# Modulation partition sums: 32x32-block transposed sums on VectorE and a folded matmul per set, in place of one-column matmuls

### What does this kernel compute?

```python
def layer(x, c, ...):                                   # twice
    mod = (jax.nn.silu(c) @ w_ada + b_ada).reshape(B, N_MOD, 1, D)     # w_ada: 1024 x 9216 per layer
    h = rmsnorm(x, norm_g[0]) * (1 + mod[:, 1]) + mod[:, 0]
    x = x + 0.5 * mod[:, 2] * swiglu(h, w_up1, w_down1)                # 1024 x 5632, 2816 x 1024
    h = rmsnorm(x, norm_g[1]) * (1 + mod[:, 4]) + mod[:, 3]
    z = h @ w_in                                                       # 1024 x 4608
    ...                                                                # pooling and retention branches
    x = x + mod[:, 5] * (merged @ w_o)
    h = rmsnorm(x, norm_g[2]) * (1 + mod[:, 7]) + mod[:, 6]
    x = x + 0.5 * mod[:, 8] * swiglu(h, w_up2, w_down2)
```

### Which lines change?

After a chunk's fourth quarter, VectorE runs one `tensor_reduce` with a transpose of 32x32 blocks over the chunk's `ada_acc` (2 sequences by 512 columns). It sums over the 32 partitions of each block and leaves in `mod_part` 16 numbers per sequence, on each of the 128 partitions: partition 32b + i has the part of partition quarter b for column 32j + i. TensorE no longer runs the eight one-column matmuls per chunk. It works only at chunks 3 and 5 of a set: four accumulating matmuls whose stationary operand is a window of a new constant (an identity of 32, repeated down the four quarters, between zeros), and whose moving operand is the strided `mod_part` of four or two chunks. Together they add up the quarters and put the columns on their partitions. `ada_acc` is now freed by the reduction (`parts_ready`) and no longer by TensorE (`mods_summed`).

```diff
--- before.py
+++ after.py
@@ -52,7 +52,8 @@
 K_ZETAS = K_ZETA + HEADS * JB
 K_GBLK = K_ZETAS + HEADS
 K_INV = K_GBLK + HEADS
-K_ALL = K_INV + GROUPS * 16
+K_FOLD = K_INV + GROUPS * 16
+K_ALL = K_FOLD + 7 * 32
 
 
 RING = 3
@@ -133,6 +134,7 @@
         c_silu = sb("c_silu", [2 * KD])
         c_by = sb("c_by", [KD, 2])
         mod_s = sb("mod_s", [24, 2])
+        mod_part = sb("mod_part", [CHUNKS, 2, 16])
         coef = sb("coef", [SETS, 3, KD, 2])
         s_old = sb("s_old", [HEADS, DK])
         s_new = [sb(f"s_new{p}", [2, DK]) for p in range(2)]
@@ -195,6 +197,7 @@
         ada_landed = [sem(f"ada_landed{n}") for n in range(RING)]
         ada_used = sem("ada_used")
         mods_summed = sem("mods_summed")
+        parts_ready = sem("parts_ready")
         c_ready = sem("c_ready")
         ones_ok = sem("ones_ok")
         acc_ready = [sem(f"acc_ready{p}") for p in range(2)]
@@ -469,8 +472,8 @@
 
         @block.tensor
         def _(pe):
-            unit, ada, pair0, pair1, squares, h0, h1, u_t, tails, yp_t, mask_t, y_t, gn_t, side_t, layers, \
-                seconds, added, heads, kz_t = tallies(19)
+            unit, pair0, pair1, squares, h0, h1, u_t, tails, yp_t, mask_t, y_t, gn_t, side_t, layers, \
+                seconds, added, heads, kz_t, chunks = tallies(19)
             pairs, hs = (pair0, pair1), (h0, h1)
 
             mm = pe.matmul
@@ -551,15 +554,23 @@
                 n, behind = divmod(place - LATE - 3, 4)
                 if behind or not 0 <= n < len(todo):
                     return
-                ada.step(4)
-                pe.wait_ge(ada_used, ada.at())
-                c = todo[n][1]
-                for g in range(2):
-                    for b in range(4):
-                        last = mm(mod_cols(c // CHUNKS, (c % CHUNKS) * 4 + b, 1)[:, 0, g:g + 1],
-                                  ada_acc[n % 2][:, g, b * P:(b + 1) * P], const[:, K_ONE:K_ONE + 1],
-                                  start=True, stop=True)
+                chunks.step()
+                s, c = divmod(todo[n][1], CHUNKS)
+                if c not in (3, 5):
+                    return
+                c0 = 0 if c == 3 else 4
+                if not mods_begun[0]:
+                    mods_begun[0] = 1
+                    pe.wait_ge(const_in, 16)
+                pe.wait_ge(parts_ready, chunks.at())
+                blocks = mod_part[:, c0:c + 1, :, :].rearrange("p c g (b a) -> p a c b g", a=4)
+                for a in range(4):
+                    last = mm(mod_cols(s, 4 * c0, 4 * (c + 1 - c0)).rearrange("p (c b) g -> p c b g", b=4),
+                              const[:, K_FOLD + 96 - 32 * a:K_FOLD + 224 - 32 * a], blocks[:, a],
+                              start=(a == 0), stop=(a == 3))
                 last.then_inc(mods_summed, 1)
+
+            mods_begun = [0]
 
             def direct_rows(c):
 
@@ -582,7 +593,6 @@
                     last = pe.matmul(mod_cols(0, j, 1)[:, 0, :], mod_row[0:2, j // 4, (j % 4) * P:(j % 4 + 1) * P],
                                      ident[0:2, 0:2], is_transpose=True, start=True, stop=True)
                 last.then_inc(rows_turned, 1)
-                ada.step(DIRECT)
 
             def column_sum(part, *hfs):
 
@@ -1179,7 +1189,7 @@
         @block.vector
         def _(dve):
             unit, ada, pair0, pair1, norms, h_t, odd_t, rounded_t, u_t, swap_t, tails, mask_t, sc_t, y_t, \
-                heads, sq_t, sums_t, gated_t, steps, chunk = tallies(20)
+                heads, sq_t, sums_t, gated_t, steps, chunk, sums = tallies(21)
             pairs = (pair0, pair1)
             groups, = tallies(1)
 
@@ -1222,7 +1232,7 @@
                 slot, to = ada.n % RING, ada_acc[n % 2]
                 dve.wait_ge(ada_landed[slot], 16 * (ada.n // RING + 1 - (DIRECT - slot + RING - 1) // RING))
                 if kp == 0 and chunk.n >= 2:
-                    dve.wait_ge(mods_summed, chunk.at(-1))
+                    dve.wait_ge(parts_ready, chunk.at(-1))
                 if kp:
                     dve.wait_ge(ada_used, ada.n)
                 for e in range(2):
@@ -1242,12 +1252,18 @@
                 ada.step()
                 if kp == 3:
                     chunk.step()
+                    dve.wait_ge(ada_used, ada.at())
+                    c = todo[n][1] % CHUNKS
+                    dve.tensor_reduce(mod_part[:, c, :, :].rearrange("p g j -> p (g j)"),
+                                      to[:, :, :].rearrange("p g (j i) -> p (g j) i", i=32),
+                                      mybir.AxisListType.X, ALU.add, apply_transpose=True).then_inc(parts_ready, 1)
                     filled(*todo[n])
 
             def filled(layer, c):
 
                 if c % CHUNKS in (3, 5):
-                    sets_due.append((layer, c // CHUNKS, c % CHUNKS, chunk.n))
+                    sums.step()
+                    sets_due.append((layer, c // CHUNKS, c % CHUNKS, sums.at()))
 
             sets_due = []
 
@@ -1277,8 +1293,8 @@
 
             def coefficients():
 
-                layer, s, c, chunks = sets_due.pop(0)
-                dve.wait_ge(mods_summed, chunks)
+                layer, s, c, summed = sets_due.pop(0)
+                dve.wait_ge(mods_summed, summed)
                 if c == 3:
                     shift_scale(s, layer)
                 else:
@@ -1664,6 +1680,7 @@
     for g, w in enumerate(WINDOWS):
         out[:, K_INV + 16 * g:K_INV + 16 * (g + 1)] = 1.0 / np.minimum(w, np.arange(16) + 1.0)
     out[:, K_EPS] = EPS
+    out[np.arange(P), K_FOLD + 96 + np.arange(P) % 32] = 1.0
     return out
 
 
```

### Where does the old version spend its time?

One profiled execution on the slowest core, in us unless ns is written; L12 is line 12 of the kernel. 1 busy time (PEld: TensorE's weight loads), 2 busy tenths in 40 slices (PEclk: granted clock), 3 DMA queues, 4 the chain that ended last, 5 costly groups with the idle time before them and its releaser, 6 DMA issues.

```text
span 2532.9 us, 42480 instructions
## 1 busy us (share of the span) xinstructions
PE 2451.6 (97%) x18917; PEld 2383.3 (94%) x18917; DVE 1400.1 (55%) x2298; ACT 669.2 (26%) x918; POOL 230.7 (9%) x242
## 2 busy tenths in 40 slices
PE   7999999899999899999999999998999998999998
PEld 3999999898899899999989999998989998999997
DVE  3776775553743677563367667736455446433333
ACT  3311122433422331122242112124233224212222
POOL 1110110200100211000021101011010002000001
PEclk9999999999999999999999999999999999999999
DMA  8455553221223355542235555532112223323322
GB/s 267 138 152 152 168 164 99 83 69 39 79 79 87 97 158 149 154 132 79 81 113 162 149 165 155 149 95 67 57 48 78 87 82 99 84 76 100 90 69 70
DMA packets 401158, 279.90 MB, mean 111 GB/s; under 512 B 10091, under 2 KB 379219, under 8 KB 400847
## 3 DMA queue, kind: packets, MB, share of 16 engines
q1 hardware_dynamic: 379027, 204.73, 28.4%
q0 software_dynamic: 18432, 67.12, 8.7%
q10 hardware_dynamic: 3515, 5.34, 0.6%
HBM read 273.74 MB, written 3.40 MB: 109 GB/s over the span
## 4 chain that ended last, share of the span: by engine, by line
PE 89%; DVE 6%; ACT 3%; issue 1%; DMA 1%; POOL 0%; SPq 0%; ACTq 0%; DVEq 0%
PE acc L496 79%; PE acc L815 4%; PE ps_mod L559 2%; DVE tmp L1297 1%; ACT h_hi L914 1%; PE acc L521 1%; DVE rstd L1290 1%; ACT w_hi L885 1%; PE ps_sum L694 1%; DVE w_lo L1214 1%; DMA ada_raw<-in_w_ada 0%; ACT tmp L920 0%; PE ps_sum L720 0%; DVE rstd L1558 0%; PE ps_misc L574 0%
## 5 line engine op out<-in xcount | busy, mean ns | idle before, releaser
L496 PE MATMUL acc<-h_hi,w_hi 128*128 128x272 f32 x3648 | 1057.7, 290 | 6.2 <-DVE w_lo L1214 5.9
L496 PE MATMUL acc<-h_hi,w_lo 128*128 128x272 f32 x3648 | 1052.8, 289 | 0.0
L496 PE MATMUL acc<-h_lo,w_hi 128*128 128x272 f32 x3648 | 1052.6, 289 | 0.0
L496 PEld LDWEIGHTS acc<-h_hi,w_hi 128*128 128x128 f32 x3648 | 689.3, 189 | 8.4 <-DVE w_lo L1214 6.7
L496 PEld LDWEIGHTS acc<-h_lo,w_hi 128*128 128x128 f32 x3648 | 689.3, 189 | 0.4
L496 PEld LDWEIGHTS acc<-h_hi,w_lo 128*128 128x128 f32 x3648 | 687.7, 189 | 0.0
L1214 DVE TENSOR_TENSOR w_lo<-raw,w_hi 128x2048 fp32r<-128x2048 f32 (+2 forms) x218 | 424.4, 1947 | 279.0 <-ACT w_hi L885 278.0
L885 ACT ACTIVATE w_hi<-raw 128x2048 fp32r<-128x2048 f32 (+2 forms) x224 | 367.9, 1643 | 335.6 <-PE acc L496 225.5
L496 PE MATMUL acc<-u_lo,w_hi 128*128 128x272 f32 x1408 | 405.5, 288 | 0.0
L496 PE MATMUL acc<-u_hi,w_lo 128*128 128x272 f32 x1408 | 405.3, 288 | 0.0
L496 PE MATMUL acc<-u_hi,w_hi 128*128 128x272 f32 x1408 | 404.7, 287 | 0.0
(11 more groups left out here) (188 smaller groups left out, 2467.0 us busy)
## 6 DMA issues: line engine op xcount, KB each, us to landing
raw<-in_w_up SPq DMA_DIRECT2D x176, 512.0 KB, 5.3
ada_raw<-in_w_ada POOLq DMA_DIRECT2D x128, 512.0 KB, 4.2
raw<-in_w_in SPq DMA_DIRECT2D x72, 512.0 KB, 4.8
raw<-in_w_down SPq DMA_DIRECT2D x64, 384.0 KB, 4.2
raw<-in_w_down SPq DMA_DIRECT2D x64, 320.0 KB, 3.4
raw<-in_w_o SPq DMA_DIRECT2D x32, 256.0 KB, 2.9
ada_raw<-in_w_ada SPq DMA_DIRECT2D x10, 512.0 KB, 6.1
raw<-in_w_pool_out SPq DMA_DIRECT2D x16, 256.0 KB, 3.0
```

Source lines behind the costliest of these rows:

```text
L496: last = mm(out, ws(a, kk), xs(b, kk), start=(kk == 0 and n == 0), stop=(kk == nk - 1 and n == 2))
```

### What were the times without the change?

| | |
|---|---|
| time, median of 3 runs | 2535.98 us (2535.05 to 2539.5) |
| span of the profiled execution | 2532.9 us |
| PE busy | 2451.6 us, 97% |
| VectorE (DVE) busy | 1400.1 us, 55% |
| ScalarE (ACT) busy | 669.2 us, 26% |
| GpSimd (POOL) busy | 230.7 us, 9% |
| chain that ended last, by engine | PE 89%, DVE 6%, ACT 3%, issue 1%, DMA 1% |
| of it, matmuls of the sums (L559) | 2% |

### What was predicted before the run?

The prediction took TensorE to set the pace in the SwiGLU stages making chunks: 53.8 us removed, 9.2 us of folds added, net 44.5 us, less 1 us for new waits, giving 2492.5 us, range 2486 to 2503 us.

### Faster or slower?

The kernel now needs 1.8% less time.

| | before | after | after, second measurement |
|---|---|---|---|
| time, median | 2536.36 us (2535.05 to 2539.5) | 2490.44 us (2489.01 to 2495.67) | 2490.86 us (2488.96 to 2494.18) |
| ratio to before, 95% interval | | 0.9822 [0.9809, 0.9835] | 0.9821 [0.9807, 0.9836] |
| span of the profiled execution | 2532.9 us | 2493.6 us | 2486.8 us |
| PE busy | 2451.6 us | 2413.0 us | 2408.0 us |
| VectorE busy | 1400.1 us | 1438.2 us | 1438.4 us |

What follows compares the result with a forecast made beforehand.

Steps and rivals of the forecast that it cites:

- The net of TensorE's terms: SwiGLU stages making modulation chunks: 53.8 us of one-column matmuls removed, 9.2 us of folds added, net 44.5 us off the path.
- The 1 us allowed for new waits: Whole kernel: 1 us in all for small new waits; the fold itself shouldn't wait for the reduction.
- two rates of other instructions: VectorE's reduction over 1024 elements: 1.0 us at the split's rate (1947 ns for 2048), 1.5 us at the multiply-add's (745 ns for 512).
- the forecast limit: SwiGLU stages making chunks: VectorE stays behind TensorE in a period of about 24.6 us even if the reduction takes 4 us.
- The prediction's way to a slower kernel: Stages making chunks: a reduction of some 8 us makes VectorE set the pace, about 2575 us; chance of slower 0.03.

### Why was the prediction right?

- **Main cause: the one-column matmuls left TensorE's path.** In the SwiGLU stages that make the modulation chunks TensorE had been busy for 25.89 of 25.89 us from one batch of one-column matmuls to the next, and VectorE for 19.08. The 32 batches of 16 instructions stood between products, 1.68 us each in the chain, and the 11 folds that replace them take 0.80 to 0.82 us each. The kernel went from 2536.36 to 2490.44 us, 45.9 us. With one-column matmuls of the same count put back among the products, on constants and with everything else of the change kept, it took 2548.59 us against 2490.86 us for the changed kernel beside it: 57.7 us, more than the whole gain, as it has the folds on top. In the traces the three stages with chunks are 46.9 to 47.2 us shorter after the change.
- **The net of TensorE's terms was some 2.5 us low, from two errors that partly cancelled.** The prediction took 1.68 us for a batch, what its own instructions occupy, and so 53.8 us for all. Put back, a batch costs 1.78 us in the stages' chain and 1.80 us by the times (57.7/32), because the products right behind it are slower by about 0.1 us (192 of them 24.18 us, against 24.07 us with no batch ahead). The prediction priced a fold at 0.84 us by the instructions of the batch; its own instructions take 0.80 to 0.82 us, but the products behind it are slower too, and 0.90 us fits the stages. So the net is 32 x 1.78 less 11 x 0.90, 47.1 us, where 44.5 us had been summed.
- **That the forecast came within 2.1 us of the time is in part luck.** The 1 us allowed for new waits didn't come: TensorE waits for the same things in both traces, none by more than 1.6 us longer or shorter, and no fold waited for VectorE's parts. By the stages alone the gain would have been 47 us, 3.5 us above the forecast 43.5. The measured 45.9 us (46.4 us in the second measurement) is about 1 us less than that. The parts of the kernel without chunks took 1339.0 us in the profile of before and 1346.6 and 1340.1 us in the two of after; the prediction did not deal with them, and why they move by microseconds is not shown.
- **VectorE's added work is free here.** The prediction put the reduction at 1.0 to 1.5 us from two rates of other instructions; it takes 1.245 us. The 32 reductions added to the kernel before, with nothing else changed, left the time at 2537.35 us (ratio 1.0004 [0.9995, 1.0013]), and done twice in the changed kernel they left it at 2487.62 us. The Trainium skill, page "Vector Engine (DVE) Microarchitecture Reference", section "The reshape front-end and per-opcode configuration", says that the transpose sustains one element per cycle per lane. An estimate from that and from the 0.96 GHz that the Trainium skill, page "Trainium Kernel Development and Optimization", section "NeuronCore Architecture", gives is 1.07 us for 1024 elements; the trace has 1.245 us, 0.18 us more.
- **How much slack VectorE has was not tested at the forecast limit, and it isn't a matter of the sum alone.** The prediction said that VectorE would stay behind TensorE with a reduction of up to 4 us, by adding up busy time per period. Done twice (2.4 us) the reduction cost nothing; done four times (4.6 us back to back) it cost 7.5 to 7.9 us over the whole kernel. VectorE was then busy for only 292.31 of 350 us in a stage, but TensorE waited twice for 2.39 us for the weight split right behind the reductions, and each wait was followed by some 3.4 us at a granted clock near 0.5. The prediction's way to a slower kernel, a reduction of some 8 us, did not come about; that length wasn't tried.
- **What did not cause it.** That `ada_acc` is freed by VectorE and no longer by TensorE gave nothing that is seen: with that release kept and the one-column matmuls back on constants, the kernel took 2548.59 us with them apart from the folds and 2559.04 us with them right ahead of the folds, both above the 2536.36 us of before.

### What carries over to other kernels?

Where one engine is busy all the time and another has idle time in every period, small operations count by what they occupy on the full one. A one-column float32 matmul is two instructions, and each cost TensorE 0.105 to 0.113 us here (1.68 to 1.80 us for 16), nearly as much as a product of 272 columns (0.125 us). Batching them per set and giving the rest to the engine with slack brings what they took in the chain. The added work is free as long as it delays nothing that the full engine needs soon, and that limit can come before the slack is used up on average. Such a sum is read from the chain, starts against starts, over a whole stage: that shows also what a small batch costs the products behind it.

### What did the runs show of the chip that was not expected?

- TensorE's clock can fall with no wait on TensorE. With 16 one-column instructions directly ahead of a fold of 8 (2.6 us together), the granted clock was 0.50 (1.2 GHz) from 277.7 to 281.1 us, and this came behind 8 of 11 folds, 1.5 us each. The kernel took 2559.04 us; with the same instructions two places apart from the folds 2548.59 us, and the clock was 1.00 in all three stages, from 80 us on. In the kernel before, whose batches stand alone, and in the kernel after, whose folds stand alone, the clock was 1.00 in them too, from 83 us on. With each reduction done four times, two waits of 2.39 us were followed by a granted clock of 0.51 and 0.53. Why 3 of the 11 folds were spared is open. The Trainium skill, page "TensorE: Matmul & The Clock Gate", section "Why this matters for your kernels", names idle gaps between bursts of matmuls as what brings throughput down in mid-kernel. Behind batch and fold there is none: TensorE was busy in the trace for all of the time ahead of the fall.
- VectorE can sum over partitions within blocks of 32 in one instruction. The Trainium skill, page "VectorE: DVE Perf Modes", section "Why `tensor_reduce` can't reduce along partition axis", says that there is no cross-lane path and sends such sums to GpSimd. Here the measurement differs: the trace has the instruction as TRANSPOSE_TENSOR_REDUCE, 128x32 from 128x1024, in 1.245 us. What was left for TensorE was to add four partition quarters, one fold for two or four chunks.
